# First loads of x and of the weights in smaller pieces, zero matmuls at the start, and the last weight step ordered by PSUM banks

**Profile.** How to read it: one execution, slowest core, us unless ns; L and a number is a source line. 1 busy time by engine, 2 the same in 40 slices (tenths; PEclk the granted TensorE clock), 3 DMA queues, 4 the chain that set the end, 5 groups by cost and what they waited for, 6 DMA issues and landing times.

```text
span 2656.9 us, 28683 instructions
## 1 busy us (share of the span) xinstructions
PE 2623.4 (99%) x12404; PEld 2188.8 (82%) x12404; DVE 1446.3 (54%) x1241; ACT 1103.3 (42%) x954; POOL 38.5 (1%) x54
## 2 busy tenths in 40 slices
PE   7999999999999999999999999999999999999998
PEld 6888888888888888888888888887888888888886
DVE  4465555544455445667658796544554544455443
ACT  4444444433344334455225344443444433344432
POOL 0000000000000000001000000000000000000000
PEclk9999999999999999999999999999999999999999
DMA  7544555566555556655324365554555556555563
GB/s 271 186 160 141 191 192 189 186 195 190 192 188 188 186 187 187 235 175 174 111 80 143 113 190 175 180 166 127 174 200 180 190 190 190 193 188 187 186 195 127
DMA packets 121132, 471.56 MB, mean 177 GB/s; under 512 B 7248, under 2 KB 7888, under 8 KB 119600
## 3 DMA queue, kind: packets, MB, share of 16 engines
q1 hardware_dynamic: 119152, 458.19, 53.0%
q0 software_dynamic: 1856, 11.54, 1.2%
HBM read 465.51 MB, written 4.19 MB: 177 GB/s over the span
## 4 chain that ended last, share of the span: by engine, by line
PE 96%; DVE 3%; ACT 1%; DMA 0%; issue 0%; SPq 0%; POOL 0%; POOLq 0%; ACTq 0%
PE ps L637 29%; PE ps L638 29%; PE ps L641 29%; PE ps L848 2%; DVE conv_out L1791 1%; PE ps L676 1%; PE ps L611 1%; PE ps L734 1%; DVE weights_lo L1593 1%; PE ps L1100 1%; PE ps L1116 1%; DMA residual<-in_x 0%; PE ps L1020 0%; PE ps L1022 0%; ACT weights_hi L1184 0%; PE ps L945 0%
## 5 line engine op out<-in xcount | busy, mean ns | idle before, releaser
L1593 DVE TENSOR_TENSOR weights_lo<-weights_raw,weights_hi 128x2048 fp32r<-128x2048 f32 x432 | 989.5, 2291 | 965.9 <-ACT weights_hi L1184 965.9
L1184 ACT ACTIVATE weights_hi<-weights_raw 128x2048 fp32r<-128x2048 f32 x432 | 828.2, 1918 | 1173.9 <-PE ps L641 1168.0
L637 PE MATMUL ps<-weights_hi,stationary_hi 128*128 128x512 f32 x2432 | 960.5, 395 | 12.0 <-DVE weights_lo L1593 7.3
L638 PE MATMUL ps<-weights_lo,stationary_hi 128*128 128x512 f32 x2432 | 949.6, 390 | 0.0
L641 PE MATMUL ps<-weights_hi,stationary_lo 128*128 128x512 f32 x2432 | 751.2, 390 | 0.0
L637 PEld LDWEIGHTS ps<-weights_hi,stationary_hi 128*128 128x128 f32 x2432 | 458.2, 188 | 109.3 <-issue 10.7
L641 PEld LDWEIGHTS ps<-weights_hi,stationary_lo 128*128 128x128 f32 x2432 | 458.2, 188 | 96.7
L638 PEld LDWEIGHTS ps<-weights_lo,stationary_hi 128*128 128x128 f32 x2432 | 458.3, 188 | 93.1 <-issue 0.7
L637 PE MATMUL ps<-weights_hi,hidden_hi 128*128 128x512 f32 x1024 | 398.8, 389 | 0.0
L638 PE MATMUL ps<-weights_lo,hidden_hi 128*128 128x512 f32 x1024 | 398.4, 389 | 0.0
L641 PE MATMUL ps<-weights_hi,hidden_lo 128*128 128x512 f32 x1024 | 315.3, 389 | 0.0
(11 more groups left out here) (290 smaller groups left out, 975.0 us busy)
## 6 DMA issues: line engine op xcount, KB each, us to landing
weights_raw<-in_w SPq DMA_DIRECT2D x128, 1024.0 KB, 5.2
weights_raw<-in_w_in SPq DMA_DIRECT2D x80, 1024.0 KB, 5.2
weights_raw<-in_w_up SPq DMA_DIRECT2D x64, 1024.0 KB, 4.8
weights_raw<-in_w_down SPq DMA_DIRECT2D x64, 1024.0 KB, 5.4
weights_raw<-in_w_out SPq DMA_DIRECT2D x32, 1024.0 KB, 5.4
weights_raw<-in_wk SPq DMA_DIRECT2D x16, 1024.0 KB, 5.3
weights_raw<-in_wv SPq DMA_DIRECT2D x16, 1024.0 KB, 5.3
weights_raw<-in_wq SPq DMA_DIRECT2D x16, 1024.0 KB, 5.3
```

Of the source, the lines that this page charges most:

```text
L637: pe.matmul(o, xh, WHI[:, slot, j, c * BANK:(c + 1) * BANK], start=first and j == 0, stop=False)
L638: pe.matmul(o, xh, WLO[:, low, j, c * BANK:(c + 1) * BANK], start=False, stop=False)
L1184: act.activation(WHI[:, s % NSPLIT], RAW[:, s % NRAW], ACT.Copy).then_inc(hi_ready, 1)
L1593: dve.tensor_tensor(WLO[:, s % NRAW], RAW[:, s % NRAW], WHI[:, s % NSPLIT].bitcast(F32), ALU.subtract).then_inc(lo_ready, 1)
```

**Starting point.**

| what | value |
|---|---|
| median of 3 runs | 2658.7 us (2655.74 to 2659.17) |
| profiled execution | 2658.73 us, its span 2656.9 us |
| TensorE (PE) busy | 2623.4 us, 99% of the span |
| VectorE (DVE), ScalarE (ACT) busy | 1446.3 us (54%), 1103.3 us (42%) |
| mean granted clock | 0.997 |
| moved from 0 to 10.28 us | 241 GB/s |
| first product (L637) | starts at 20.07 us |
| spacing of the products' matmuls | 0.43 us up to 24.47 us, 0.23 us from 25.24 us |
| last product (L641, two matmuls) | 2644.97 us, for 0.61 us |
| GpSimd's (POOL) last instruction | ends at 2650.26 us |

**Computes.**

```python
def rmsnorm(x, g):
    return x * lax.rsqrt(jnp.mean(x * x, axis=-1, keepdims=True) + 1e-6) * g

def first_block(x, ...):
    proj = rmsnorm(x, norm_mix_g) @ w_in           # 2048 -> 4096
    x = x + mixers(proj) @ w_out                   # pooling and dilated attention
    x = x + jnp.square(jax.nn.relu(rmsnorm(x, norm_mlp_g) @ w_up)) @ w_down
    return rmsnorm(x, norm_final_g)

def second_block(x, mem, ...):
    x = x + hybrid_mixer(rmsnorm(x, norm_mix_g_2), ...)       # delta rule and convolutions
    x = x + memory_cross_attention(rmsnorm(x, norm_xa_g_2), mem, ...)
    x = x + jnp.square(jax.nn.relu(rmsnorm(x, norm_mlp_g_2) @ w1)) @ w2   # 2048 -> 8192 -> 2048
    return rmsnorm(x, norm_final_g_2)
```

**Patch.** x is loaded in four pieces of 512 columns; the first is issued by ScalarE's queue, the others by SyncE's. The first weight step is loaded and split in two halves, each a row tile, and the first product waits for four transposed tiles and the first half. TensorE multiplies zeros (three matmuls, one and four, 256 columns each) between these first waits, and ScalarE runs one small copy early. In the last weight step each of the four banks gets all its matmuls in a row, and its addition, sum of squares, scale, gain and store follow by pieces; the first 1024 columns are squared and multiplied by the gain while the last column block is computed. Three loads of tables now share one semaphore. Short new tiles and the semaphores are left out of the diff below.

```diff
         minus_ones = small("minus_ones", [P, TT])
+        ss_last = small("ss_last", [P, TT, 2])
+        ss_part = small("ss_part", [P, TT])
+        table_warm = small("table_warm", [P, 1])
...
         ROWS = at("final_rows", [P, TT, D], A0 + 0)
+        LAST = at("last_columns", [P, TT, COLS], A0 + 64)
+        ZEROS = at("zeros", [P, T], A0 + 80)
...
             def load_x(n):
-                cols = slice(n * COLS, (n + 1) * COLS)
-                sp.dma_start(X[:, :, cols], x.rearrange("(t p) d -> p t d", p=P)[:, :, cols]).then_inc(x_landed[n], 16)
+                cols = slice(n * BANK, (n + 1) * BANK)
+                sp.dma_start(X[:, :, cols], x.rearrange("(t p) d -> p t d", p=P)[:, :, cols]).then_inc(x_landed[min(n, 2)], 16)
...
-            load_x(0)
+            first = blocks(w_in)[0, :, :, IN_COLS[0] * COLS:(IN_COLS[0] + 1) * COLS]
+            sp.dma_start(RAW[:, 0, 0], first[:, 0]).then_inc(first_landed, 16)
+            sp.dma_start(RAW[:, 0, 1], first[:, 1]).then_inc(raw_landed[0], 16)
+            load_x(1)
             for n in range(4):
                 for k in range(PS):
-                    load(S_IN + n * PS + k, blocks(w_in)[k, :, :, IN_COLS[n] * COLS:(IN_COLS[n] + 1) * COLS])
+                    if (n, k) != (0, 0):
+                        load(S_IN + n * PS + k, blocks(w_in)[k, :, :, IN_COLS[n] * COLS:(IN_COLS[n] + 1) * COLS])
                     if (n, k) == (0, 1):
-                        load_x(1)
+                        load_x(2)
+                        load_x(3)
                     elif (n, k) == (0, NRAW - 1):
...
             for t in range(TT):
-                sp.wait_ge(x_final, t + 1 + TT)
-                sp.dma_start(out[t * P:(t + 1) * P, :], ROWS[:, t, :]).then_inc(out_landed, 16)
-            sp.wait_ge(out_landed, 16 * TT)
+                sp.wait_ge(early_final, t + 1)
+                sp.dma_start(out[t * P:(t + 1) * P, 0:COLS], X[:, t, 0:COLS]).then_inc(out_landed, 16)
+            sp.wait_ge(out_landed, 16 * 2 * TT)
...
             for t in range(TT):
+                pool.wait_ge(last_sq, t + 1)
+                own.mark(pool.tensor_scalar(ss_part[:, t:t + 1], ss[:, TT * N_F2 + t:TT * N_F2 + t + 1], D * EPS, None, ALU.add))
+            for t in range(TT):
                 col = slice(TT * N_F2 + t, TT * N_F2 + t + 1)
-                pool.wait_ge(sq_done, TT * N_F2 + t + 1)
-                own.mark(pool.tensor_scalar(ms[:, col], ss[:, col], 1.0 / D, EPS, ALU.mult, ALU.add))
+                part = ss_part[:, t:t + 1]
                 own.wait()
-                pool.tensor_tensor(rstd[:, col], ms[:, col], halves[:, 0:1], ALU.pow).then_inc(rstd_ready, 1)
+                pool.wait_ge(last_sq, TT + 2 * t + 1)
+                own.mark(pool.tensor_tensor(part, part, ss_last[:, t, 0:1], ALU.add))
+                own.wait()
+                pool.wait_ge(last_sq, TT + 2 * t + 2)
+                own.mark(pool.tensor_scalar(ms[:, col], ss_last[:, t, 1:2], part, 1.0 / D, ALU.add, ALU.mult))
+                own.wait()
+                pool.tensor_tensor(rstd[:, col], ms[:, col], halves[:, 0:1], ALU.pow).then_inc(last_rstd, 1)
...
-                pe.wait_ge(hi_ready, s + 1)
-                pe.wait_ge(lo_ready, s + 1)
+                if s == 0:
+                    pe.wait_ge(first_hi, 1)
+                    pe.wait_ge(first_lo, 1)
+                else:
+                    pe.wait_ge(hi_ready, s + 1)
+                    pe.wait_ge(lo_ready, s + 1)
                 slot, low, group = s % NSPLIT, s % NRAW, GROUPS[p]
...
                         pe.wait_ge(o_free, before[-1] + 1)
+                    if s == S_END - 1:
+                        last_quarters(hi, lo, k, slot, low, group, t)
+                        continue
                     for j in range(STEP):
+                        if (s, t, j) == (0, 0, 1):
+                            pe.wait_ge(hi_ready, 1)
+                            pe.wait_ge(lo_ready, 1)
                         xh = hi[:, k + j, t * P:(t + 1) * P]
...
                         mm.then_inc(t0_done, 1)
-                mm.then_inc(w_used, 1)
+                if s < S_END - 1:
+                    mm.then_inc(w_used, 1)
+            def last_quarters(hi, lo, k, slot, low, group, t):
+                for c in range(2):
+                    o = ps[:, 4 * group + 2 * t + c, :]
+                    for j in range(STEP):
+                        xh = hi[:, k + j, t * P:(t + 1) * P]
+                        xl = lo[:, k + j, t * P:(t + 1) * P]
+                        pe.matmul(o, xh, WHI[:, slot, j, c * BANK:(c + 1) * BANK], start=False, stop=False)
+                        pe.matmul(o, xh, WLO[:, low, j, c * BANK:(c + 1) * BANK], start=False, stop=False)
+                        mm = pe.matmul(o, xl, WHI[:, slot, j, c * BANK:(c + 1) * BANK], start=False, stop=j == STEP - 1)
+                    mm.then_inc(last_done, 1)
...
+            def keep_busy(n):
+                for _ in range(n):
+                    pe.matmul(ps[:, 7, 0:T], ZEROS[:, 0:P], ZEROS[:], start=True, stop=True)
+            pe.wait_ge(zeros_ready, 1)
+            keep_busy(3)
             vec_turn()
+            keep_busy(1)
             def during_wq_in(k, j):
-                if (k, j) == (2, 0):
+                if (k, j) == (1, 0):
                     pe.wait_ge(x_landed[1], 16)
+                    turn_tiles(residual, 4, 8, 1)
+                elif (k, j) == (2, 0):
+                    pe.wait_ge(x_landed[2], 32)
                     pe.wait_ge(ht_lo, KT * H_IN + KT // 2)
...
             pe.wait_ge(x_landed[0], 16)
-            turn8(residual, 0, 1)
+            turn_tiles(residual, 0, 4, 1)
+            keep_busy(4)
             pe.wait_ge(vec_ready, 1)
...
                             split_turned(H_IN2, lambda k: G_IN2 + k, 0, 0)
+                        elif m == 1 and half == 1 and k == HALF_STEPS - HK // STEP + 4:
+                            for t, o in enumerate((out0, out1)):
+                                act.wait_ge(o, p0 + 5)
+                                act.activation(LAST[:, t, :], X[:, t, 0:COLS], ACT.Square,
+                                               accum_out=ss[:, TT * N_F2 + t:TT * N_F2 + t + 1]).then_inc(last_sq, 1)
...
+            act.dma_start(X[:, :, 0:BANK], x.rearrange("(t p) d -> p t d", p=P)[:, :, 0:BANK]).then_inc(x_landed[0], 16)
+            act.wait_ge(halves_ready, 1)
+            act.activation(table_warm[:], halves[:, 0:1], ACT.Copy)
             act.wait_ge(vec_ready, 1)
-            split_turned(H_IN, lambda k: G_IN + k, 0, 1)
-            split_next(S_IN - 1)
+            split_tiles(H_IN, lambda k: G_IN + k, 0, 4, 1)
+            act.wait_ge(first_landed, 16)
+            act.activation(WHI[:, 0, 0], RAW[:, 0, 0], ACT.Copy).then_inc(first_hi, 1)
+            act.wait_ge(raw_landed[0], 16)
+            act.activation(WHI[:, 0, 1], RAW[:, 0, 1], ACT.Copy).then_inc(hi_ready, 1)
             for n in range(4):
...
                     split_next(S_IN + n * PS + k)
-                    if (n, k) == (0, 2):
+                    if (n, k) == (0, 0):
+                        split_tiles(H_IN, lambda k: G_IN + k, 4, 8, 1)
+                    elif (n, k) == (0, 2):
                         split_turned(H_IN, lambda k: G_IN + k, 1, 1)
                     elif (n, k) == (0, 3):
-                        for n_x in range(2):
-                            act.wait_ge(x_landed[n_x], 16)
+                        for n_x in range(3):
+                            act.wait_ge(x_landed[n_x], 32 if n_x == 2 else 16)
                         squares_of(X, N_IN)
...
             mlp(1, S_MLP2, P_MLP2, N_MLP2, H_MLP2, G_MLP2)
-            for t, o in enumerate((out0, out1)):
-                act.wait_ge(o, P_MLP2 + 2 * HALF_PASSES)
-                act.activation(ROWS[:, t, :], X[:, t, :], ACT.Square, accum_out=ss[:, TT * N_F2 + t:TT * N_F2 + t + 1]).then_inc(sq_done, 1)
+            def square_last(t, c):
+                act.wait_ge(last_added, 2 * t + c + 1)
+                act.activation(ps[:, 2 * t + c, :], X[:, t, COLS + c * BANK:COLS + (c + 1) * BANK], ACT.Square,
+                               accum_out=ss_last[:, t, c:c + 1]).then_inc(last_sq, 1)
+            def scale_early(t):
+                act.wait_ge(last_rstd, t + 1)
+                act.wait_ge(gained, TT)
+                act.activation(X[:, t, 0:COLS], X[:, t, 0:COLS], ACT.Copy, scale=rstd_of(N_F2, t)).then_inc(early_final, 1)
+            for t in range(TT):
+                for c in range(2):
+                    square_last(t, c)
+                    if (t, c) == (1, 0):
+                        scale_early(0)
+            scale_early(1)
+            for t in range(TT):
+                act.wait_ge(last_final, t + 1)
+                act.dma_start(out[t * P:(t + 1) * P, COLS:D], LAST[:, t, :]).then_inc(out_landed, 16)
...
                             split_turned(H_IN2, lambda k: G_IN2 + k, 0, 0)
-                        elif k == HALF_STEPS:
```

(79 more changed lines are left out.)

**Forecast.** With TensorE busy 99% of the span, only the stretches before the first and after the last product could move: start 7.9 us plus tail 1.7 us, together 9.6 us, gives 2649.0 us, range 2644.5 to 2653.

**Outcome.** New time over old: 0.9955, so close to no change.

The changed kernel took 2645.63 us (median of 5 runs, 2645.01 to 2646.20) against 2658.70 us before: a ratio of 0.9955 with a 95% interval of 0.9945 to 0.9966, 13.1 us less. The profiled execution took 2645.98 us, its span 2644.1 us against 2656.9.

What follows compares the result with a forecast made beforehand.

Steps and rivals of the forecast that it cites:

- This step: Start: a 0.5 MB x piece, four splits and half a weight step bring the first product 8.4 us earlier.
- the pieces would share the engines and x land no earlier: Strongest no-gain case, at the start: only 4.9 us go, half is taken back, 2656 us; within 0.2% had chance 0.09.
- The first product was forecast for 11.7 us: Start: x near 7 us, then 0.8 transposes, 1.5 splits, 0.95 and 1.15 half weight step, small gaps; before 20.07.
- the one that let x set the start: Start: the chain begins with the x transfer; a 0.5 MB piece beside half a weight step lands near 7 us.
- Waits at the second and third weight steps: After the first weight step: the next two become tight, 1.5 us taken off for waits.
- The zeros were to save 1 us: First products: a dozen at 0.43 instead of 0.23 us apart cost about 2.3 us; zero matmuls may save 1.
- the start's sum: Start of the kernel, first product, waits and zero matmuls taken together: 7.9 us saved.
- The tail: After the last product: working in halves cuts 11.3 us to 9.6, 1.7 saved.
- ScalarE's early scaling: Tail: ScalarE's scaling of the early columns holds its last square back by 0.55 us.
- the store: End of the tail: up to 1.5 MB of stores start together, priced 1 us longer than the 4.2 us before.
- only the two ends can move: Whole kernel: TensorE is busy 99% and the middle keeps its order, so only before first and after last product can move.

**Why the prediction came out as it did.**

The kernel became faster, 2645.63 us where 2649.0 was forecast and 2644.5 to 2653 allowed: 13.1 us gained instead of 9.6. Run again beside 15 more runs of the kernel before, it gained 11.6 us (2646.68 against 2658.24). The main cause of the gain is the shorter chain before the first product, which moved from 20.07 to 12.60 us. In the traces of before and after, the start gives 8.9 us (7.9 in a second profile of the changed kernel), the tail 2.3 and a place in the middle 1.55.

**The first product comes earlier because work and loads go by pieces.** This step was right. With the pieces of the start undone, and the zeros, the early table load and the new tail kept, the first product started at 19.10 us and only 1.73 us of the start's gain were left. With only the transfers made whole again, all on SyncE's queue, and the work still in pieces, it started at 14.95 us and 6.60 us were left. So the larger share, 4.9 us, comes with passing four tiles of x and half a weight step from engine to engine: 5.2 us instead of 8.7 pass from the first transpose of x to the first product, and the products stay 0.23 us apart, where with whole pieces some of them stood 0.43 apart. Of the 4.9 us, 0.6 belongs to x, which was there that much earlier in the one run than in the other. The smaller transfers, with the first of x on ScalarE's queue, give 1.3 to 2.3 us. That the pieces would share the engines and x land no earlier did not come about: the first of them landed at 6.0 us, the whole half of x at 10.2 before.

**The first product was forecast for 11.7 us and came at 12.60, in a second profile at 13.62.** One step that was off is the one that let x set the start. The x piece landed at 6.0 us, earlier than the 7 forecast, but the 64 KB identity took 5.3 us to land, until 6.5; the vectors are transposed with it ahead of x, and a zero matmul stands in between, so that the first transpose of x came at 7.54 us, not at 7. The steps behind it took 5.06 us where 4.7 was forecast. In the second profile the identity landed 0.1 us later, but the vectors' transposes and the zero matmul took 1.94 us instead of 1.06. Where all first loads went through SyncE's queue, the identity took 2.7 us (with the work in whole pieces) and 2.5 us (with the work in pieces). No run put the x piece alone on the other queue, so the queue's share in this is not split from that of the small pieces. In "DMA: Bandwidth & Descriptors", section "Issuing engines are not separate DMA queues", the Trainium skill says that transfers issued by different engines run on the same 16 DMA engines and interleave. The trace agrees: the x piece on ScalarE's queue landed 5.3 us after its issue, and the vectors and the identity on SyncE's queue, issued at about the same time, 5.5 and 5.3 us after theirs.

**Waits at the second and third weight steps were priced at 1.5 us; there were none** beyond 0.8 us of transposes that moved in behind the first step.

**The zeros were to save 1 us of the 2.3 that the slow pace of the first products cost; in the changed kernel all of it is gone.** The first product came 7.47 us earlier, the transposes took 0.8 back, and the rest of the 8.92 us by which the weight steps moved, 2.25 us, is the pace: the products stood 0.23 us apart from the second one on. Without the zeros TensorE idled 3.2 us, the products stood 0.43 us apart up to 16.2 us, and about 0.7 of the 2.25 us was spared all the same, so the zeros give 1.5 us there. Against the second profile they give only 0.5, as its first product came 1.1 us later than without zeros (13.62 against 12.52), 0.85 of it the zero matmul ahead of the transposes of x. In "TensorE: Matmul & The Clock Gate", Part 1, the Trainium skill gives TensorE an idle clock of 1.2 GHz and a busy one of 2.4 GHz. The trace agrees on the two levels: the spacing of 0.43 us falls to 0.23.

So the start's sum was forecast as 8.4 - 1.5 + 1 = 7.9 us and measured as 7.47 - 0.8 + 2.25 = 8.9, in the second profile 6.45 - 0.8 + 2.25 = 7.9. That it came so near the forecast is luck, as the misses offset one another.

**The tail was forecast at 9.6 us and took 9.0 (11.3 before).** With the new tail alone and the old start it took 9.1; the median was then 2.25 us shorter, which those runs do not separate from no gain (ratio 0.9985 to 1.0004). ScalarE's early scaling did hold back its last square, by 0.84 us where 0.55 was forecast. The term that was mis-sized is the store: up to 1.5 MB at once were to cost 1 us more than the 4.2 before, but the stores took 4.5 us.

**That only the two ends can move does not fit the traces.** Near 1632 us, where TensorE runs 16 matmuls of two columns each, the granted clock is at 1.2 GHz for 6.8 us in the profile of before and for 3.4 us in both profiles of the changed kernel; that is 1.55 and 1.66 us. The forecast rested on TensorE being busy 99% of the span, but in the slow stretch it is busy too, 6.80 of 6.80 us. The new start alone and the new tail alone both kept the 6.8 us, and the changed kernel without zeros had 3.4. It is not settled whether the change has a part in it: the profile of before is of a run of 2658.73 us, and none of the runs of that kernel near 2655 us was traced. Without it the gain is 10.2 to 11.2 us (7.9 to 8.9 of start and 2.3 of tail).

**What to carry to other kernels.**

Ahead of the first product, cut what the engines hand to each other, not only the transfers: four tiles and half a weight step cut the time from the first transpose of x to the first product by 3.5 us (8.7 to 5.2) while x still came in whole. Look at the smallest transfer that the chain needs first; here 64 KB of identity came to set the start once a 0.5 MB piece was issued beside it and smaller pieces behind. The products kept the fast pace with 0.4 to 1.5 us of wait behind the zero matmuls, not with 3.5, and at the slow pace zeros can themselves stand in the chain: one took 0.85 us ahead of the transposes of x, and with x whole four ended last before the first product.

**What was not expected of the hardware.**

- The identity's 64 KB landed 2.5 to 2.7 us after issue when all first loads were issued by SyncE, and 5.2 to 5.4 us after it with a 0.5 MB load on ScalarE's queue and smaller pieces behind.
- TensorE was at the low clock while it was busy all the time (6.80 of 6.80 us in the kernel before), from 16 matmuls of two columns each on, in all eight profiles: for 6.8 us where the clock fell 2.2 to 2.8 us after the first of these matmuls, for 3.4 us where it fell 4.1 to 4.7 us after it.
- Zeros that ended 3.53 us ahead of the products left the clock high for about 1.2 us of products (19.10 to 20.3 us), and then it fell for 3.4 us while TensorE was busy.
- At the start of the kernel before, the products stand 0.43 us apart from 20.07 to 24.47 us, but the granted clock reads 1.00 there; without the zeros the changed kernel shows the same pace, and 0.50, from 12.9 to 16.3 us. So at this start the pace is read from the spacing.
